# A two-layer hybrid decoder trunk: six moves in the order of the work, mask products in fp32r, one branch hint taken out

**Profiler page.** One profiled execution on the slowest core, in us unless ns is written; L12 is line 12 of the kernel. 1 busy time (PEld: TensorE's weight loads), 2 busy tenths in 40 slices (PEclk: granted clock), 3 DMA queues, 4 the chain that ended last, 5 costly groups with the idle time before them and its releaser, 6 DMA issues.

```text
span 1225.4 us, 18147 instructions
## 1 busy us (share of the span) xinstructions
PE 1108.0 (90%) x7032; PEld 989.0 (81%) x7033; DVE 814.0 (66%) x845; ACT 664.5 (54%) x700; POOL 341.6 (28%) x293
## 2 busy tenths in 40 slices
PE   2697989889999997999998869999997999999996
PEld 2697979769988995999997558899785878787885
DVE  6563868658867875426337457745577787979796
ACT  2414665544333334345854537634575787768774
POOL 1758557860100103785667300000000000000001
PEclk9988989999999999899999869999998999999998
DMA  9966655457887986454334418756686898989892
GB/s 336 321 240 227 241 175 204 155 206 259 316 284 249 347 301 195 139 172 140 136 121 139 136 37 308 270 170 208 203 301 228 308 341 293 346 291 333 311 322 86
DMA packets 142172, 287.85 MB, mean 235 GB/s; under 512 B 9988, under 2 KB 69532, under 8 KB 141852
## 3 DMA queue, kind: packets, MB, share of 16 engines
q1 hardware_dynamic: 132188, 260.43, 61.6%
q0 software_dynamic: 6832, 26.22, 6.0%
q10 hardware_dynamic: 3088, 0.28, 0.2%
HBM read 285.86 MB, written 1.05 MB: 234 GB/s over the span
## 4 chain that ended last, share of the span: by engine, by line
PE 70%; DVE 12%; ACT 5%; DMA 4%; issue 4%; POOL 3%; DVEq 0%; SPq 0%; ACTq 0%; POOLq 0%
PE ps L830 68%; DVE acc L1687 4%; POOL wl L625 2%; DMA ring<-in_w_in 2%; ACT wh L1376 2%; DVE wl L625 1%; DVE big L1971 1%; DMA ring<-in_w_down_dense 1%; DMA ring<-in_w_gate_dense 1%; PE ps L1129 1%; DVE x L1855 1%; ACT xn L1560 1%; DMA ring<-in_w_br_b 1%; DVE big L1845 1%; DVE xn L1789 1%
## 5 line engine op out<-in xcount | busy, mean ns | idle before, releaser
L1376 ACT ACTIVATE wh<-ring 128x2048 fp32r<-128x2048 f32 (+3 forms) x146 | 264.9, 1824 | 189.2 <-DMA ring<-in_w_in 44.0
L625 POOL TENSOR_TENSOR wl<-ring,wh 128x512 fp32r<-128x512 f32 (+2 forms) x224 | 299.4, 1371 | 135.4 <-ACT wh L1376 128.0
L830 PE MATMUL ps<-hTh,wl 128*128 128x256 f32 x976 | 272.7, 279 | 0.0
L625 DVE TENSOR_TENSOR wl<-ring,wh 128x2048 fp32r<-128x2048 f32 (+1 forms) x90 | 193.2, 2169 | 66.9 <-ACT wh L1376 66.9
L830 PE MATMUL ps<-hTh,wh 128*128 128x256 f32 x760 | 214.7, 282 | 3.3 <-DVE hTl L1667 2.1
L625 DVE TENSOR_TENSOR wl<-ring,whx 128x2048 fp32r<-128x2048 f32 (+2 forms) x90 | 182.1, 2048 | 46.8 <-ACT whx L1376 46.8
L830 PE MATMUL ps<-hTl,wh 128*128 128x256 f32 x760 | 212.1, 279 | 0.0
L1376 ACT ACTIVATE whx<-ring 128x2048 fp32r<-128x2048 f32 (+2 forms) x90 | 154.1, 1722 | 62.8 <-DMA ring<-in_w_down_dense 27.5
L830 PEld LDWEIGHTS ps<-hTh,wl 128*128 128x128 f32 x976 | 186.0, 191 | 0.0
L792 POOL TENSOR_SCALAR var<-ss 128x1 f32<-128x1 f32 (+1 forms) x17 | 4.9, 290 | 576.6 <-ACT xn L1343 576.3
L830 PEld LDWEIGHTS ps<-hTh,wh 128*128 128x128 f32 x760 | 144.3, 190 | 6.1 <-issue 5.8
(11 more groups left out here) (256 smaller groups left out, 2142.0 us busy)
## 6 DMA issues: line engine op xcount, KB each, us to landing
ring<-in_w_down_moe SPq DMA_DIRECT2D x40, 1024.0 KB, 5.0
ring<-in_w_in SPq DMA_DIRECT2D x38, 1024.0 KB, 5.3
ring<-in_w_gate_moe SPq DMA_DIRECT2D x32, 1024.0 KB, 7.2
ring<-in_w_up_moe SPq DMA_DIRECT2D x32, 1024.0 KB, 5.5
ring<-in_w_ada SPq DMA_DIRECT2D x24, 1024.0 KB, 8.5
ring<-in_w_ada POOLq DMA_DIRECT2D x24, 1024.0 KB, 7.3
ring<-in_w_gate_moe SPq DMA_DIRECT2D x16, 768.0 KB, 4.5
ring<-in_w_up_moe SPq DMA_DIRECT2D x16, 768.0 KB, 4.5
```

The source lines that it names most:

```text
L625: last = eng.tensor_tensor(low_of(key)[:, c], ring[:, slot(key), c], high_of(key)[:, c].bitcast(F32), ALU.subtract)
L830: return pe.matmul(o, a, b, start=start, stop=stop, **kw)
L1376: act.activation(high_of(key), ring[:, slot(key), 0:width(key)], ACT.Copy).then_inc(high, 1)
```

**Old kernel.**

| what | value |
|---|---|
| median of 3 runs | 1227.6 us (1226.58 to 1231.25) |
| the profiled execution's own time | 1227.28 us |
| its span | 1225.4 us |
| TensorE busy | 1108.0 us, 90% |
| VectorE busy | 814.0 us, 66% |
| ScalarE busy | 664.5 us, 54% |
| GpSimd busy | 341.6 us, 28% |
| chain that ended last | PE 70%, DVE 12%, ACT 5%, DMA 4%, issue 4%, POOL 3% |
| TensorE clock granted, mean | 0.958 of full |
| DMA | 287.85 MB, mean 235 GB/s |

**Reference program.**

```python
for layer in range(2):
    mod = silu(c) @ w_ada[layer] + b_ada[layer]          # 6 rows: shift, scale, gate, twice
    h = rmsnorm(x, g0) * (1 + sc1) + sh1
    proj = h @ w_in                                      # 20 slots of up to 256 columns
    # split: q_a, lat, k_rope, q_idx, k_idx, w_idx, u_pool, q_c, k_c, v_c, gates
    lat = rmsnorm(lat, g_lat)                            # latent -> keys and values of branch A
    y_a = top-k attention over rotary q_a and (k_rope, lat @ w_uk), lat @ w_uv
    y_b = multiscale_pool(u_pool)
    y_c = stick_breaking_attention(q_c, k_c, v_c)        # masked: key position < query position
    merged = g_a * (y_a @ w_br_a) + g_b * (y_b @ w_br_b) + g_c * (y_c @ w_br_c)
    x = x + gt1 * rmsnorm(merged @ w_out, g1)
    h = rmsnorm(x, g2) * (1 + sc2) + sh2
    y = swiglu(h) if layer == 0 else moe_swiglu(h)       # 2816 wide; or top 2 of 8 experts, 1408 wide
    x = x + gt2 * rmsnorm(y, g3)
```

**Patch.**

- The scaling of the latent by its root moves on VectorE from ahead of the rotary turns behind all of them.
- The hint of the jump at the end of the few-token body is taken out.
- The branch products run block of rows by block of rows (all parts of one bank, then the next bank) instead of part by part. The wait for each weight slot moves into the first block; the slot of the last branch is released in the last block.
- GpSimd makes the low part of the second layer's first slot ahead of the roots of the first layer's last norm, instead of behind them.
- The mask products of the stick-breaking attention take fp32r copies of their two operands, which ScalarE makes once at the start.
- Small moves: the first product starts on quarters of the first slot's low part; the last addition and the output's store are made in halves; the low part of the first attended tile is made in the middle of the second softmax.

```diff
 # GpSimd
             for l in range(DEPTH):
-                lower_parts([("in", l, j) for j in range(4 if l == 0 else 1)])
-                if l > 0:
+                if l == 0:
+                    lower_parts([("in", l, j) for j in range(4)])
+                else:
                     for t in range(TT):
                         inverse_root(5 * l, t)
                     lower_parts([("in", l, j) for j in range(1, 4)])
...
                 if l == 0:
                     load_quarters(quarters[2:])
+                    lower_parts([("in", 1, 0)])
                 for t in range(TT):
                     inverse_root(5 * l + 4, t)
 # TensorE
-                mm(b[:, 0:P], ident, const("before"), False, False, skip_group_check=True)
-                mm(b[:, T:T + P], ident, const("before"), False, True, skip_group_check=True).then_inc(full_of("stick", l, h), 1)
+                mm(b[:, 0:P], mask_ident[:, :], mask_before[:, :], False, False, skip_group_check=True)
+                mm(b[:, T:T + P], mask_ident[:, :], mask_before[:, :], False, True, skip_group_check=True).then_inc(full_of("stick", l, h), 1)
...
-                    wait_split(pe, ("in", l, j))
+                    if (l, j) != (0, 0):
+                        wait_split(pe, ("in", l, j))
...
                                 wait_h(l, 0, k)
+                                if l == 0 and k < KD - 2 and k % 2 == 0:
+                                    pe.wait_ge(first_low, k // 2 + 1)
+                                if l == 0 and k == KD - 2:
+                                    wait_split(pe, ("in", 0, 0))
...
-                    for n_part, (key, n, k, y) in enumerate(parts):
-                        first, final = n_part == 0, n_part == len(parts) - 1
-                        wait_split(pe, key)
-                        w = pair_tile(key, D, n)
-                        for m in range(4):
-                            if first:
-                                wait_free(pe, "br", l, i, m)
+                    for m in range(4):
+                        wait_free(pe, "br", l, i, m)
+                        for n_part, (key, n, k, y) in enumerate(parts):
+                            first, final = n_part == 0, n_part == len(parts) - 1
+                            if m == 0 and k % 2 == 0:
+                                wait_split(pe, key)
+                            w = pair_tile(key, D, n)
                             for half in range(2):
...
-                            if final:
-                                last.then_inc(full_of("br", l, i, m), 1)
-                        if key[2] == 2 and k == 1:
-                            last.then_inc(br_used, 1)
+                            if m == 3 and key[2] == 2 and k == 1:
+                                last.then_inc(br_used, 1)
+                        last.then_inc(full_of("br", l, i, m), 1)
...
                         with nc.body("pe_few_tokens", valid_engines=[pe.engine]):
-                            ahead = pe.mark_branch_hint_location()
                             few_tokens(e)
-                            pe.br("pe_expert_end").branch_hint(ahead)
+                            pe.br("pe_expert_end")
 # ScalarE
                 if l == 0:
+                    act.wait_ge(consts_loaded, 32)
+                    act.activation(mask_ident[:, :], ident, ACT.Copy).then_inc(masks, 1)
+                    act.activation(mask_before[:, :], const("before"), ACT.Copy).then_inc(masks, 1)
 # VectorE
                 wait_read(dve, "in", l, 1)
-                wait_root(5 * l + 1, TT - 1)
-                for t in range(TT):
-                    last = dve.tensor_scalar(latn[:, t, :], natP[:, t, C_LAT:C_LAT + LAT], rstd[:, 5 * l + 1, t:t + 1], None, ALU.mult)
-                last.then_inc(lat_ready, 1)
                 link(rope(heads_view(C_QA, HA), HA))
...
                 dve.tensor_copy(ki[:, :, HEAD:P], natP[:, :, C_KI:C_KI + HEAD]).then_inc(qi_ready, 1)
+                wait_root(5 * l + 1, TT - 1)
+                for t in range(TT):
+                    last = dve.tensor_scalar(latn[:, t, :], natP[:, t, C_LAT:C_LAT + LAT], rstd[:, 5 * l + 1, t:t + 1], None, ALU.mult)
+                last.then_inc(lat_ready, 1)
...
+                if n == 5 * (DEPTH - 1) + 4:
+                    for half in range(2):
+                        c = slice(512 * half, 512 * half + 512)
+                        dve.scalar_tensor_tensor(out=x[:, t, c], in0=resid[:, t, c], scalar=rstd[:, n, t:t + 1], in1=x[:, t, c],
+                                                 op0=ALU.mult, op1=ALU.add).then_inc(out_ready, 1)
+                    return
 # the queue of stores
-                sp.wait_ge(x_added, TT * (2 * DEPTH - 1) + t + 1)
-                sp.dma_start(out[0, t * P:(t + 1) * P, :], x[:, t, :]).then_inc(stored, 16)
+                for half in range(2):
+                    c = slice(512 * half, 512 * half + 512)
+                    sp.wait_ge(out_ready, 2 * t + half + 1)
+                    sp.dma_start(out[0, t * P:(t + 1) * P, c], x[:, t, c]).then_inc(stored, 16)
```

More of the change, by code:

```diff
@@ L414, in build_trunk @@
         minus_half = sb("minus_half", [P, TT])
+        mask_ident, mask_before = sb("mask_ident", [P, P], F32R), sb("mask_before", [P, P], F32R)
         rstd = sb("rstd", [P, DEPTH * 5, TT])
@@ L468, in build_trunk @@
         hT_low = sem("h_low_parts")
+        first_low = sem("first_slot_low_parts")
+        out_ready = sem("output_halves")
+        masks = sem("mask_operands")
         yb_high = sem("pooled_high_parts")
@@ L625, in lower_part @@
                 last = eng.tensor_tensor(low_of(key)[:, c], ring[:, slot(key), c], high_of(key)[:, c].bitcast(F32), ALU.subtract)
+                if key == ("in", 0, 0) and i < pieces - 1:
+                    last.then_inc(first_low, 1)
             last.then_inc(low[w], 1)
@@ L766, in _ @@
             for t in range(TT):
-                sp.wait_ge(x_added, TT * (2 * DEPTH - 1) + t + 1)
-                sp.dma_start(out[0, t * P:(t + 1) * P, :], x[:, t, :]).then_inc(stored, 16)
-            sp.wait_ge(stored, 16 * TT)
+                for half in range(2):
+                    c = slice(512 * half, 512 * half + 512)
+                    sp.wait_ge(out_ready, 2 * t + half + 1)
+                    sp.dma_start(out[0, t * P:(t + 1) * P, c], x[:, t, c]).then_inc(stored, 16)
+            sp.wait_ge(stored, 16 * 2 * TT)
         @block.gpsimd
@@ L946, in stick_logits @@
                 if h == 0:
+                    pe.wait_ge(masks, 2)
                     wait_read(pe, "in", l, 5)
@@ L1769, in stick_softplus, with attended_low @@
                 dve.tensor_tensor(s, r, s, ALU.add).then_inc(stick_sp, 1)
+            def attended_low(l, t):
+                dve.wait_ge(ya_high, 2 * l + t + 1)
+                c = slice(t * P, (t + 1) * P)
+                dve.tensor_tensor(yaT[1][:, :, c], bank("av", l, t)[:, 0:3 * P].rearrange("p (m n) -> p m n", m=3),
+                                  yaT[0][:, :, c].bitcast(F32), ALU.subtract).then_inc(free_of("av", l, t), 1)
             def softmax(l, t):
@@ L1784, in softmax @@
                 dve.tensor_reduce(nmax[:, l, t, :], v, AX.X, ALU.max, negate=True).then_inc(max_done, 1)
+                if t == 1:
+                    attended_low(l, 0)
                 dve.wait_ge(exp_done, TT * l + t + 1)
@@ L1803, in pooled_low @@
                 last.then_inc(free_of("yb", l), 1)
[L1805 to L1810, removed]
             def merge(l):
@@ L2066, in _ @@
                     read_after(j)
-                    if j == SOFTMAX[0] + 3:
-                        attended_low(l, 0)
                     if 13 <= j < 13 + HC and j % 2 == 0:
```

**Outcome.** Run time went down by 1.6%.

The changed kernel takes 1211.96 us (median of 4 runs, 1208.17 to 1213.19) against 1229.42 us for the kernel before in the same comparison (4 runs, 1226.58 to 1232.78). The ratio is 0.9837, 95% interval 0.9809 to 0.9866: faster by 1.6%. The forecast was 1210 us.

A forecast was written before the change was run, and what follows sets the result against it. TensorE, busy 90% of the span and carrying 70% of the chain of waits, was taken as the bound; 4 + 3.5 + 2 + 2.4 + 0.7 + 5 = 17.6 us gives 1210 us, range 1202 to 1222 us.

The forecast's parts named there:

- The latent's scaling behind the rotary turns: First layer: without the latent's wait for its root, conditioning sums, loads behind them and TensorE's load wait come 2 us earlier.
- The branch hint: Loop's head: without the hint the one 7.4 us stop may vanish; 5 us taken as mean of vanishing and staying.
- The feared case: Unhinted, seven few-token experts each fetch their target late, up to 7.4 us: 44 us, time near 1259 us; slower: 0.09.
- GpSimd's low part ahead of the roots: Start of second mixer: low part made in GpSimd's idle time, last normalized tile near 486.5 instead of 490.5 us: 4 us.
- The branch products by blocks of rows: Blocks end earlier, so the merge starts earlier; half of TensorE's two 3.6 us waits for the merged low part: 3.5 us.
- The held slot: Last branch's weight slot, released only near its end, holds ScalarE's next split; so only half, 3.5 us, is counted.
- The masks in one pass: A head's two mask products fall from 0.46 us to some 0.16 in one pass; eight heads, 2.4 us.
- The output in halves: End of the kernel: storing the output in halves saves 0.7 us of the last transfer.
- The early start of the first slot: First slot's early start ends in the next slot's wait for GpSimd and gives nothing.

**Why the prediction was right in its sum, and which steps missed.**

The forecast was 1210 us out of six gains that added up to 17.6 us. Measured were 1212 us, a gain of 17.5 us. That the sum came out is luck: two errors of 5 us and more went opposite ways, and a third gain came by another wait than the one forecast.

**The latent's scaling behind the rotary turns: forecast 2 us, in truth the main cause.** The forecast read VectorE's idle row ahead of the latent and took the wait for the root as its price. It did not ask why five of the six turns, operations on 128 x 96 elements, took 1.2 to 1.35 us each, when the first of them took 0.25 us. The 2 us themselves did not come: the turns start at 62.2 us in the changed kernel and at 61.8 before, since their inputs are copied out 2.8 us later there. With this edit alone the kernel took 1221.3 us against 1230.5, ratio 0.9913 (0.9888 to 0.9938), about half of the whole gain; with this edit alone taken out of the changed kernel, the first layer's transposes came at 113.2 us instead of 101.4 and the ratio was 0.9886 (0.9842 to 0.9929) instead of 0.9837 (0.9809 to 0.9866). And with the latent left where it was, but GpSimd held until the turns were done, the turns took 0.25 us each and the kernel 1221.1 us, ratio 0.9925 (0.9896 to 0.9954). So the mechanism is interference: VectorE's small additions and products of two on-chip tiles, run beside GpSimd's subtraction of two tiles, take five times their time. Before, both followed the same root, VectorE at 61.4 us and GpSimd at 61.9. The 5 us lost there held the conditioning sums, the sums held a slot, and the single load queue held the projection's weights behind it: their load was issued at 73.2 us instead of 67.5, and the DMA engines moved 3 and 43 GB/s in the two stretches of 5 us from 65 us on, instead of 147 and 381. So TensorE stood 8.0 us at one slot, and behind the stop it ran at a granted clock of 0.50 of full from 102.3 to 106 us, where the changed kernel has 1.00. The Trainium skill says in "SBUF — State Buffer", under "Who interferes with whom", that a VectorE instruction with two SBUF inputs contends with a GpSimd instruction that reads SBUF. The traces agree, with 1.3 against 0.25 us.

**The branch hint: forecast 5 us, as the mean of a stop that vanishes or stays; it was worth nothing that the runs show.** The stop of 7.4 us at the end of the third expert became one of 6.95 us at the end of the first, and with the hint put back into the changed kernel it stood at the third again, 6.5 us long, at a ratio of 0.9863 (0.9822 to 0.9904), not to be told from 0.9837. The other traces agree: with the hint it is the third, without it the first. The stretch of the experts and the end grew by 1.3 us, 500.64 to 501.93. The feared case, a late fetch at every one of the seven short experts, did not come either: without the hint the five later ends of short experts that go back to the loop's head pass freely. The Trainium skill says in "Runtime: NRT & Kernel Launch", under "Instruction fetch mechanics", that a taken branch to a page that is not held forces a fetch before execution goes on. Whether the one long stop of an execution is such a fetch, no trace here shows; why it stands at the first or the third end stays open.

**GpSimd's low part ahead of the roots: forecast 4 us, mechanism right, somewhat more.** TensorE's wait for the first normalized tile of the second layer fell from 8.6 to 3.5 us, the stretch from the dense layer to the next transposes by 5.6 us. With this edit alone the kernel took 1225.1 us against 1233.8, ratio 0.9938 (0.9913 to 0.9964). VectorE's step lost its interference too, as forecast: 2.4 and 2.2 us became 1.4 and 1.3.

**The branch products by blocks of rows: forecast 3.5 us, as half of TensorE's two waits for the merged low part; about right in size, but not by that wait.** The wait fell only from 7.2 to 6.7 us. What is gone are 3.9 us of waiting for the low parts of the attended tiles, each of which frees a bank that the branch products need. The forecast did not name them. In the kernel before, the two stops are:

```profile
216.63 0.38 PE L830 MATMUL ps<-ybTh,wh 128*128 128x256 f32 x1 [2.21 <-DVE yaTl L1809]
...
649.71 0.38 PE L830 MATMUL ps<-ycTh,wh 128*128 128x256 f32 x1 [1.71 <-DVE yaTl L1809]
```

They had different cures. The second layer's is the order of the blocks: the bank is that of the last block, which now comes last. The first layer's waited for the bank of the second block, and VectorE set about freeing it only at 216.0 us, behind two conditioning sums. The block order would delay the need for it by six products, 0.7 us. It is the small move that takes this stop away, the low part of the first attended tile made in the middle of the second softmax: it now starts at 199.8 us. The forecast's sum holds no term for that move, and neither edit was run alone, so this division is read from the traces and the kernel and not shown by a run.

The held slot, which the forecast took off, is seen. VectorE and ScalarE in the changed kernel's timelines, first layer:

```profile
231.58 1.35 DVE L1839 TENSOR_TENSOR hTl<-pT,hTh 128x512 fp32r<-128x512 f32 x1 [1.28 <-ACT hTh L1594]
```

```profile
229.12 1.91 ACT L1390 ACTIVATE wh<-ring 128x2048 fp32r<-128x2048 f32 x1 [5.86 <-PE ps L840]
230.93 0.61 ACT L1594 ACTIVATE hTh<-pT 128x512 fp32r<-128x512 f32 x1
```

ScalarE waits 5.9 us for the slot that is released in the last block, and the merged tile's high part, next in its order, comes behind that. From the exponentials of the first softmax to the output projection, by the two chains of waits, the first layer's stretch fell from 55.6 to 53.8 us and the second layer's from 54.1 to 51.9, together 4.0 us.

**The masks in one pass: forecast 2.4 us, mis-sized.** The two mask products of a head now hold TensorE for 0.27 us instead of 0.46:

```profile
143.66 0.44 PE L840 MATMUL ps<-mask_before,mask_ident 128*128 128x128 f32 x2
143.93 0.33 PE L840 MATMUL ps<-hTh,wh 128*128 128x256 f32 x1
```

For eight heads that is 1.5 us; the forecast had taken 0.16 us as what is left. **The output in halves: forecast 0.7 us**; from the last products to the end it is 11.4 us instead of 11.9, 0.5 us. **The early start of the first slot: forecast nothing.** With it taken out of the changed kernel the ratio was 0.9818 (0.9768 to 0.9867) against 0.9837, so the time shows nothing; the first layer's transposes came at 103.5 us without it and at 101.4 with it, and by the output projection both kernels were at 233.1 us.

What was given back: in the first layer the stretch from the transposes to the exponentials grew by 1.8 us, 76.1 to 77.9, and a pause of 1.6 us on "issue" stands right behind the transposes in it, which the kernel before did not have. Without the early start the same stretch is 76.7 us, so part of what was given back is the 2 us that the early start had brought. It was not taken apart further.

**What to carry to other kernels.**

Ask of every operation on the chain whether it takes what its size asks for: a group whose longest is five times its shortest at one shape may be waiting inside, as these turns were, though the trace books it as busy. Where VectorE and GpSimd both read pairs of tiles, let a wait of one fall on the work of the other. A move that only fills an idle gap can be worth more than the gap when the operation also leaves the other engine's stretch. A wait row of an engine that was taken for the price may stand beside the price: hold the other engine, keep the wait, and see.

**What the runs showed of the hardware.**

Five VectorE operations on 128 x 96 elements took 1.2 to 1.35 us each beside GpSimd's subtractions and 0.25 to 0.28 us each without them; a conditioning sum over 128 x 1024 took 1.3 us alone and 2.2 us beside them. Behind a stop of 8.0 us TensorE's granted clock was 0.50 of full from 102.3 to 106 us. TensorE stopped once in a loop of eight experts for 5.4 to 7.4 us at a short body's end, in every trace: at the third expert with a hint on the jump (five traces, one with a second stop of 2.7 us at the first), at the first without (three traces).
